# Attention scores two steps ahead of the value products, convolution on 128 rows, and one accumulator emptied at a time

**Profiler page.** One profiled execution on the slowest core, in us unless ns is written; L12 is line 12 of the kernel. 1 busy time (PEld: TensorE's weight loads), 2 busy tenths in 40 slices (PEclk: granted clock), 3 DMA queues, 4 the chain that ended last, 5 costly groups with the idle time before them and its releaser, 6 DMA issues.

```text
span 3464.3 us, 52232 instructions; the slowest of 8 cores (3453.9 to 3464.3 us)
## 1 busy us (share of the span) xinstructions
PE 3162.1 (91%) x18596; PEld 1462.8 (42%) x18596; DVE 1352.4 (39%) x2656; ACT 1120.2 (32%) x1577; POOL 285.2 (8%) x329
## 2 busy tenths in 40 slices
PE   3899998887878999999999999989777799999998
PEld 1344443444433444444444444434333344444443
DVE  2232325464443343323253231536545333531315
ACT  3301015136774233010150101412676622501014
POOL 1000002031100000000010000122100000100001
PEclk8999999889999999999999999979899999999999
DMA  7535265224613213031311213241100222313012
GB/s 173 89 54 101 42 100 165 58 39 81 109 24 107 42 32 67 13 69 19 60 31 25 49 25 61 86 110 31 29 2 2 73 63 46 55 25 61 13 37 98
DMA packets 55960, 204.93 MB, mean 59 GB/s; under 512 B 7392, under 2 KB 13856, under 8 KB 41888
## 3 DMA queue, kind: packets, MB, share of 16 engines
q0 software_dynamic: 18624, 138.11, 22.6%
q1 hardware_dynamic: 37088, 63.48, 5.6%
HBM read 308.21 MB, written 25.17 MB: 96 GB/s over the span
## 4 chain that ended last, share of the span: by engine, by line
PE 79%; DVE 7%; ACT 4%; issue 4%; DMA 4%; SPq 1%; DVEq 1%; POOL 0%; ACTq 0%; POOLq 0%
PE ps L580 34%; PE ps L601 17%; PE ps L858 6%; PE ps L623 4%; PE ps L888 3%; ACT hT L1039 3%; PE ps L788 3%; PE ps L804 2%; PE ps L630 2%; DMA arena<-c_rope 2%; PE ps L872 2%; PE ps L865 2%; PE ps L557 1%; DVE arena L1296 1%; PE ps L691 1%
## 5 line engine op out<-in xcount | busy, mean ns | idle before, releaser
L580 PE MATMUL ps<-nT,arena 128*128 128x512 bf16 x5632 | 1226.5, 380 | 17.9 <-ACT nT L939 11.9
L580 PEld LDWEIGHTS ps<-nT,arena 128*128 128x128 bf16 x5632 | 550.7, 98 | 687.5 <-issue 32.5
L960 ACT ACTIVATE arena<-ps 128x512 f32<-128x512 f32 x352 | 209.2, 597 | 1336.9 <-PE ps L580 1333.2
L1131 DVE TENSOR_TENSOR arena<-arena,ps 128x512 bf16<-128x512 f32 x352 | 241.1, 687 | 961.2 <-PE ps L580 923.4
L601 PE MATMUL ps<-arena 128*128 128x512 bf16 x2816 | 611.7, 379 | 0.0
L1039 ACT ACTIVATE hT<-ps 128x1024 bf16<-128x1024 f32 (+1 forms) x424 | 413.9, 996 | 127.8 <-PE ps L788 79.9
L601 PEld LDWEIGHTS ps<-arena 128*128 128x128 bf16 x2816 | 275.3, 98 | 331.5
L1155 DVE SCALAR_TENSOR_TENSOR hT<-ps,der,hT 128x512 f32<-128x512 f32 x384 | 287.1, 749 | 282.9 <-PE ps L601 282.9
L788 PE MATMUL ps<-hT 128*128 128x512 bf16 x824 | 281.8, 402 | 10.9 <-DVE hT L1286 10.8
L804 PE MATMUL ps<-hT 128*128 128x65 bf16 x3296 | 176.5, 197 | 99.1 <-ACT hT L1039 56.8
L804 PEld LDWEIGHTS ps<-hT 128*128 128x128 bf16 x3296 | 139.5, 100 | 281.0 <-issue 270.5
(11 more groups left out here) (130 smaller groups left out, 2001.3 us busy)
## 6 DMA issues: line engine op xcount, KB each, us to landing
arena<-ffn_w_in POOLq DMA_DIRECT2D x44, 1024.0 KB, 8.7
arena<-ada_w POOLq DMA_DIRECT2D x36, 1024.0 KB, 10.3
arena<-ffn_w_out POOLq DMA_DIRECT2D x8, 2048.0 KB, 20.0
hold<-hT SPq DMA_DIRECT2D x8, 2048.0 KB, 7.5
hT<-hold SPq DMA_DIRECT2D x8, 2048.0 KB, 19.4
arena<-mix_gab POOLq DMA_DIRECT2D x16, 768.0 KB, 7.3
hT<-xT SPq DMA_DIRECT2D x4, 2048.0 KB, 28.3
outT<-hT SPq DMA_DIRECT2D x16, 512.0 KB, 2.8
```

The costliest lines, as they stand in the source:

```text
L580: m = e.matmul(PS(b + a), lhsT=sv[:, kc, a, cc * 128:(cc + 1) * 128], rhs=N_(kc, tb), start=(kc == 0), stop=(kc == 7))
L960: e.activation(out=sab[n % 3], in_=PS(2 * (n % 3)), func=AF.Silu).then_inc(*silu_ok.mark((l, i, c, tb)))
L1131: e.tensor_tensor(out=gbuf[:, c - c0, tb * 512:(tb + 1) * 512], in0=sab[n % 3], in1=PS(2 * (n % 3) + 1), op=ALU.mult).then_inc(*g_ok.mark(k))
```

**Timings so far.**

| what | before |
|---|---|
| median of the runs | 3489.69 us |
| the profiled execution's own time | 3465.9 us |
| its span, slowest core (all cores 3453.9 to 3464.3) | 3464.3 us |
| TensorE busy | 3162.1 us, 91% |
| VectorE busy | 1352.4 us, 39% |
| ScalarE busy | 1120.2 us, 32% |
| the chain that ended last: PE, DVE, ACT, issue, DMA | 79%, 7%, 4%, 4%, 4% |
| mean granted TensorE clock, core 4 | 0.964 |

**Computes.**

```python
def compress(t, j):                       # blocks of 32 tokens, every 16
    blk = t[:, win_idx] + pe[j][None, None, :, None, :]
    h = jax.nn.silu(jnp.einsum('bnlgd,ldf->bngf', blk, w1[j]))
    return h @ w2[j]
...
s_c = einsum('bsghd,bngd->bsghn', qr, kc) * scale        # 127 compressed keys
p_c = softmax(where(m_c, s_c, NEG)) * m_c
o_cmp = einsum('bsghn,bngd->bsghd', p_c, vc)
imp = einsum('bsgn,nj->bsgj', sum(p_c, axis=3), overlap) # 32 blocks of 64 keys
_, sel_idx = lax.top_k(imp, 16)
...
o_s = softmax(scores of the selected blocks) @ values
o_w = softmax(scores of the last 512 tokens) @ values
o = g[..., 0:1] * o_cmp + g[..., 1:2] * o_s + g[..., 2:3] * o_w
```

**Modification.** TensorE makes the scores of step i + 2 ahead of the value products of step i, with three buffers of exponentials instead of two. VectorE takes the window accumulator out behind its own last tile and the selected one at the row's end. The selection's transpose stands at place min(5, n - 3) of a row instead of min(6, n - 2). The modulation products are cut in quarters, one every second step. The convolution runs on 128 rows (two of a block's 32 tokens at once) and on both groups' columns; the shifted second half is copied by DMA, and its weights are loaded once instead of twice. The tables of the rotation come in four pieces, the first ahead of the last store of h; the order of the front's units is another; the gates are made from an exponential instead of a sigmoid; and the last transpose of attention stands in the merge. The core of the diff:

```diff
     mix_gab_d = dram("mix_gab", [2, 8, 128, 3072])
-    peT_d = dram("cmp_peT", [2, 64, 2, 32])
-    w1_d = dram("cmp_w1", [2, 64, 2 * 32 * 128])
+    peT_d = dram("cmp_peT", [2, 128, 2, 16])
...
-        cmpT = av(24 * KB, 8 * KB, BF16).rearrange("p (j t) -> p j t", j=2)
-        w1v = av(40 * KB, 16 * KB, BF16).rearrange("p (j l f) -> p j l f", j=2, l=32)
+
+        CW = S + 16
+        cmpX = av(24 * KB, 8 * CW, BF16).rearrange("p (j g t) -> p j g t", j=2, g=2)
+        w1v = av(41 * KB, 8 * KB, BF16).rearrange("p (j l f) -> p j l f", j=2, l=16)
...
-        pT = [hv((58 + 2 * i) * KB, 2 * KB) for i in range(2)]
+        pT = [hv((58 + 2 * i) * KB, 2 * KB) for i in range(2)] + [av(93 * KB, 2 * KB, BF16)]
...
-        MOD_ROW = 4
+        MOD0 = 16
+
+        def mod_row(n):
+
+            return STEPS[MOD0 + 2 * n][0] + 1
...
-        FRONT += [("bt",), ("conv", 0), ("rope", 4), ("comp", 0), ("V", 4), ("conv", 1), ("rope", 5), ("comp", 1), ("V", 5), ("V", 6), ("V", 7)]
-        for n in range(6, 12):
-            FRONT += [("rope", n), ("u", n - 6)]
-        FRONT += [("u", 6), ("u", 7)]
+        FRONT += [("bt",), ("conv", 0), ("rope", 4), ("comp", 0), ("V", 4), ("conv", 1), ("rope", 5), ("comp", 1), ("V", 5)]
+        FRONT += [("rope", 6), ("V", 6), ("rope", 7), ("V", 7)] + [("rope", n) for n in range(8, 12)] + [("u", i) for i in range(8)]
+        fillers = [("V", i) for i in range(8, 12)] + [("u", i) for i in range(8, 16)] + [("V", 12), None, ("V", 13), None]
         for tq in range(16):
-            FRONT += [("v", tq), ("u", tq + 8) if tq < 8 else ("V", tq)]
+            FRONT += [("v", tq)] + ([fillers[tq]] if fillers[tq] else [])
             if tq >= 2:
                 FRONT += [("sp", tq - 2)]
-        FRONT += [("sp", 14), ("sp", 15)]
+        FRONT += [("V", 14), ("sp", 14), ("V", 15), ("sp", 15)]
...
-                e.wait_ge(*fo_mm.after((l, 0, 14, 3, 7)))
-                for half in range(2):
-                    e.dma_start(out=w1v[half * 64:half * 64 + 64].rearrange("p j l f -> p (j l f)"),
-                                in_=w1_d[l]).then_inc(*d_cmpw.mark((l, half)))
+
+                e.wait_ge(*d_hout.after((l, 3)))
+                e.dma_start(out=w1v.rearrange("p j l f -> p (j l f)"), in_=w1_d[l]).then_inc(*d_cmpw.mark((l, 1)))
...
-                    n = r - MOD_ROW + 3
-                    if n >= 3 and n < len(later):
-                        ring_load(*later[n])
+                    while free and mod_row(4 * free[0] + 3) <= r + 1:
+                        ring_load(*later[free.pop(0) + 3])
...
+                    if tb == 3:
+                        e.wait_ge(*fo_mm.after((l, 0, 14, 3, 7)))
+                        e.dma_start(out=rope[:, :, 0:512], in_=rope_d[:, :, 0:512]).then_inc(*d_rope[0].mark(l))
...
-                e.dma_start(out=rope, in_=rope_d).then_inc(*d_rope.mark(l))
+                for tb in range(1, 4):
+                    cols = slice(tb * 512, (tb + 1) * 512)
+                    e.dma_start(out=rope[:, :, cols], in_=rope_d[:, :, cols]).then_inc(*d_rope[tb].mark(l))
...
+                e.wait_ge(*cmp_cp.after((l, 3, 1)))
+                for j in range(2):
+                    e.dma_start(out=cmpX[64:128, j, 0, 16:S], in_=cmpX[0:64, j, 0, 32:CW]).then_inc(*d_sh.mark((l, j, 0)))
+                    e.dma_start(out=cmpX[0:64, j, 1, 16:S], in_=cmpX[64:128, j, 1, 0:S - 16]).then_inc(*d_sh.mark((l, j, 1)))
...
+            def mod_part(s, fc):
+
+                key = ("mod", 1, s)
+                r = filled(key)
+                sv = slot_ap(r).rearrange("p (k f) -> p k f", k=8)
+                if fc == 0:
+                    e.wait_ge(*d_slot[r % 3].after(key))
+                    if s == 0:
+                        take(7)
+                m = mod_chunk(sv, s * 4 + fc, fc)
...
-                        for ll in range(32):
-                            m = e.matmul(PS(banks[0], 0, 128, 0, 1), lhsT=w1v[0:64, j, ll, :], rhs=peT[:, j, ll:ll + 1], start=(ll == 0), stop=(ll == 31))
+                            e.wait_ge(*d_sh.after((l, 1, 1)))
+                        for ll in range(16):
+                            m = e.matmul(PS(banks[0], 0, 128, 0, 1), lhsT=w1v[:, j, ll, :], rhs=peT[:, j, ll:ll + 1], start=(ll == 0), stop=(ll == 15))
                         m.then_inc(*conv_mm.mark((l, "pe", j)))
                         leave(banks[0], pe_ok, (l, j))
                         take(banks[1])
-                        take(banks[2])
-                        for ll in range(32):
+                        for ll in range(16):
+                            m = e.matmul(PS(banks[1], 0, 128, 0, 2 * NCMP), lhsT=w1v[:, j, ll, :],
+                                         rhs=cmpX[:, j, :, 16 + ll:16 + ll + 16 * (NCMP - 1) + 1:16], start=(ll == 0), stop=(ll == 15))
+                        m.then_inc(*conv_mm.mark((l, "h", j)))
+                        leave(banks[1], hc_ok, (l, j))
...
-                                         lhsT=pT[i % 2][:, j * 512 + hh * 128:j * 512 + (hh + 1) * 128], rhs=Vall[:, kt, vi, :],
+                                         lhsT=pT[i % 3][:, j * 512 + hh * 128:j * 512 + (hh + 1) * 128], rhs=Vall[:, kt, vi, :],
-                            leave(bacc, av_ok, (l, r))
+                            leave(bacc, av_ok, (l, r, br - 1))
...
-                cmp_qk(0)
                 for b in range(4):
                     take(b)
+                cmp_qk(0)
                 scores(0)
-                cmp_pv(0)
+                scores(1)
                 for i, (r, place, tiles) in enumerate(STEPS):
                     n = NROW[r]
-                    if i < LAST:
-                        scores(i + 1)
+                    if i + 2 <= LAST:
+                        scores(i + 2)
+                    if i == 0:
+                        cmp_pv(0)
                     if place == 0 and r < 31:
                         cmp_qk(r + 1)
                     values_of(i)
                     if r > 0 and place == min(1, n - 1):
-                        fin(r - 1)
+                        fin(l, r - 1)
                     if r < 31 and place == min(2, n - 1):
                         cmp_pv(r + 1)
-                    if r < 31 and ROWS[r + 1][1] >= FIRST_SEL and place == min(6, n - 2):
+                    if r < 31 and ROWS[r + 1][1] >= FIRST_SEL and place == min(5, n - 3):
                         sel_t(r + 1)
-                    if place == n - 1 and r >= MOD_ROW and steps:
-                        mod(*steps.pop(0))
-                fin(31)
+                    if steps and i >= MOD0 and (i - MOD0) % 2 == 0:
+                        mod_part(*steps[0])
+                        steps.pop(0)
...
+                            fin(l, 31)
...
-                        e.activation(out=cmpT[:, j, tb * 512:(tb + 1) * 512], in_=PS(banks[0]), func=AF.Copy).then_inc(*cmp_cp.mark((l, tb, j)))
+                        e.activation(out=cmpX[0:64, j, 0, 16 + tb * 512:16 + (tb + 1) * 512], in_=PS(banks[0], 0, 64), func=AF.Copy)
+                        e.activation(out=cmpX[64:128, j, 1, tb * 512:(tb + 1) * 512], in_=PS(banks[0], 64, 128), func=AF.Copy).then_inc(*cmp_cp.mark((l, tb, j)))
...
-                e.activation(out=gates, in_=gates, func=AF.Sigmoid).then_inc(*ga_ok.mark(l))
+                e.activation(out=gates, in_=gates, func=AF.Exp, scale=-1.0).then_inc(*ga_ok.mark(l))
...
-                    if i >= 2:
-                        e.wait_ge(*pv_mm.after((l, i - 2)))
-                    e.activation(out=pT[i % 2][:, 0:n * 512], in_=psum[:, i % 2 * 1024:i % 2 * 1024 + n * 512], func=AF.Exp,
+                    if i >= 3:
+                        e.wait_ge(*pv_mm.after((l, i - 3)))
+                    e.activation(out=pT[i % 3][:, 0:n * 512], in_=psum[:, i % 2 * 1024:i % 2 * 1024 + n * 512], func=AF.Exp,
...
-                        e.wait_ge(*d_rope.after(l))
...
+                    if n < 4:
+                        e.wait_ge(*d_rope[n].after(l))
...
-                def branches(r):
+                def branch(r, b):
 
                     g, qt = ROWS[r]
-                    ba4 = psum[:, 4 * 512:6 * 512].rearrange("p (b h c) -> p b h c", b=2, h=4)
-                    e.wait_ge(*pv_mm.after((l, ROW0[r] + NROW[r] - 1)))
-                    step(e.reciprocal(out=rdb[:].unsqueeze(3), in_=ba4[:, :, :, 64:65]), ("ard", r))
-                    step(e.tensor_tensor(out=cfb[:], in0=gates[:, qt, g, :, 1:3].rearrange("p h b -> p b h"), in1=rdb[:], op=ALU.mult), ("acf", r))
-                    e.tensor_tensor(out=atmp, in0=ba4[:, :, :, 0:64], in1=cfb[:].unsqueeze(3).broadcast_to([128, 2, 4, 64]),
-                                    op=ALU.mult).then_inc(*av_ok.mark((l, r)))
-                    e.wait_ge(*av_ok.after((l, r)))
-                    e.wait_ge(*six_ok.after((l, "ya", r)))
-                    step(e.tensor_tensor(out=yatok[r % 2], in0=yatok[r % 2], in1=atmp[:, 1], op=ALU.add), ("ayt", r))
```

(80 more changed lines are left out.)

38 lines of the change are left out of this document (13 added, 25 removed).

**Predicted.** In attention no engine was taken as full, ScalarE as busiest (226 of 311 us in layer 2), idling on waits exchanged with TensorE. Gains of 41 + 55 + 24 + 5 = 125 us off 3466 gave 3340 us, range 3280 to 3415.

**After the run.** Run time went up by 3.2%.

| what | before | after |
|---|---|---|
| median of five runs | 3468.68 us | 3595.81 us |
| the profiled execution's span, slowest core | 3464.3 us | 3573.5 us |
| TensorE, VectorE, ScalarE busy | 91%, 39%, 32% | 89%, 39%, 31% |
| granted TensorE clock, attention of layer 1, of layer 2 | 0.91, 0.93 | 0.83, 0.84 |

The kernel became slower: after over before is 1.0321, with a 95% interval of 1.0265 to 1.0376.

What follows compares the result with a forecast made beforehand.

Steps and rivals of the forecast that it cites:

- The modulation products: Layer 1's attention: 17.3 us behind whole rows; spread between steps they hide in TensorE's slack, layer 1 gaining 55 us.
- the price of the selection's chain: Attention: compressed value product to selection's transpose, 5.0 us; transpose comes before it ends, leaving ScalarE 1 to 2 us idle in 15 rows.
- two finished tiles: Attention: scores two steps ahead leave ScalarE a finished tile whenever it ends one; the case against calls this two tiles in hand.
- The gain of the lookahead: Attention: scores two steps ahead fill ScalarE's waits; layer 2 takes 270 us instead of 311, gaining 41, layer 1 gains 55.
- the busiest engine: Layer 2's attention: ScalarE is busiest, 226 us of 311, no engine full; about 226 us of it stays.
- The value products' waits: Layer 2's attention: TensorE idles 52.4 us for exponentials and accumulators; the row-end wait of about 0.8 us should nearly vanish.
- The rest, front and merge: Outside attention: 12 us a layer from the front, 24 in all, and 5 us for the merge's start.
- The convolution's products: Front: 128 products of 64 rows become 32 of 128 rows and twice the columns, about 9 of 15.1 us, twice.
- The wait for the rotation: Front: the wait of 11.2 us for rotation and its tables falls by about half, as the tables come in quarters.
- consecutive rotations: Front: rotations without products between them take some of the gain back, leaving 12 us a layer.
- The case against: Attention and front: delayed selection chain and late modulation tiles stall TensorE, rotations give the front's gain back; ends near 3440 us.
- late modulation tiles: Attention, part of the case against: with the delayed selection chain they stall TensorE longer than two tiles in hand cover.

**Why the prediction was wrong.**

The forecast was 125 us faster; the kernel became 109 us slower in the profiled execution. The main cause of the measured outcome is the selection of the next row's blocks: TensorE meets the selection's transpose, in its own fixed order, before VectorE has finished the chain that feeds it, and stands for 3.8 us on average in each of 32 rows, 121.6 us in all against 22.2 us before. Without the selection the changed kernel took 3408 us instead of 3575, the kernel before 3424 instead of 3466: the change made the selection 125 us dearer, which is more than the whole loss. Counted by rows of the attention, the rows in which a selection runs took 114 us longer, and without the selection none of it was left (313.7 us changed, 313.6 before); the short rows, which have no selection, took 27 us longer, and 29 with the selection left out; and the rest of the kernel took 32 us less.

**The failed step: the price of the selection's chain.** The prediction named it, and allowed 1 to 2 us of ScalarE idle in each of 15 rows of a layer; two finished tiles were to be in hand. In one row of layer 2, followed in the timeline, ScalarE idled 5.17 us and TensorE stood for 3.62. Three terms were mis-sized.
- The chain, from the compressed value product to the transpose, took 5.0 us before and 6.8 now, for the window accumulator's 1.6 us stand ahead of it on VectorE. The prediction saw this work there and gave it no time. (In the row followed the last 0.6 us of the wait were for bank 6, which the transpose takes and VectorE empties behind the selection.) With this work moved behind the selection, and nothing else, the kernel took 3506 us, 69 us less, and the wait fell from 121.6 to 71.6 us.
- The time for it shrank: scores two steps ahead need the selection a step earlier, and the steps in between are shorter (from the timelines, about 1.0 us a tile in this row, 1.2 in a row of before). With scores one step ahead and the transpose a place later the kernel took 3492 us, 83 us less.
- The cover was not two tiles. When TensorE began to wait, ScalarE had 0.9 us of its last tile left; and when the transpose had come, 2.5 us passed before ScalarE's next exponential began, for the next scores are those of the new row and wait for the copied selection.

The Trainium skill ("PSUM — Partial Sum Buffer", "Engine vs sequencer instructions") says that matmuls start and complete in program order. The trace agrees: the scores and value products behind the transpose begin only after the 3.62 us wait.

**The gain of the lookahead, forecast at 41 us in layer 2 and 55 in layer 1, was not there even without the selection.** The wait that ate it was put at nothing. The prediction did not see that the next row's compressed scores stood behind the scores two steps on, which wait for an exponential, while ScalarE takes the compressed exponential ahead of the row's second tile. Without the selection ScalarE waited 128.5 us for them (65.6 us in the kernel before without the selection), and the two attention stretches took 562.8 us against 533.7, 29 us more, all of it in the short rows. With these products moved ahead of the lookahead as well, and without selection, the attention took 511.7 us: of the 96 us forecast 22 were reached, 41 us less in the long rows and 19 more in the short ones, where the compressed scores still wait for their bank. That kernel took 3364 us, 60 us less than the kernel before without selection; the other 38 us came outside attention. With the selection in place the same move gave 32 us (3543 us). The prediction also took ScalarE for the busiest engine, with 226 of 311 us; by the engines' busy times TensorE was busier in layer 2's attention, 223.2 against 211.9 of 299 us.

**The value products' waits vanished as forecast, but a part of them only moved.** The 52.4 us that they waited in layer 2's attention became 0.0. The 24.5 us for accumulators went for good: with the scores one step ahead again, TensorE waited 6 us for them over the whole kernel, 36.6 before the change. The 25.1 us for exponentials turned into 49.5 us ahead of the scores, which need the banks that the exponentials read.

**The modulation products caused no wait in attention, before or after,** though they were busy 25.5 us in pieces instead of 17.3. They were to bring 14 us more in layer 1 than in layer 2; layer 1's attention took 9.5 us longer than layer 2's before and 5.0 after, so at most about 4.5 us came of it.

**The rest, front and merge, forecast at 29 us, came to 32, but not for the reasons given: that the sum fits is luck.** The convolution's products gave nothing: 32 products of 254 columns kept TensorE 14.9 us, 128 of 127 columns 15.1 us, where 6 us had been forecast. The wait for the rotation, which was to fall by half, became 12.6 us in layer 2 (11.2 before) and 16.9 in layer 1 (11.4); that consecutive rotations gave back what the split tables brought is argued, not shown. Other waits of the front vanished: 7.4 and 5.9 us of the token products for weights and rotations, and 3.7 us in each layer ahead of the convolution. No run took the front's parts one by one, so how its 32 us divide stays open.

**The clock followed the waits, as far as the runs show.** TensorE's granted clock in the attention stretches fell from 0.91 and 0.93 to 0.83 and 0.84, a mix of its two levels of 1.2 and 2.4 GHz. In the kernel without selection and with the compressed scores moved ahead it was 0.93 and 0.94, with the same order of scores two steps ahead. In the row of the timeline it was 1.00 from 2776.0 to 2780.9 us, ahead of the 3.62 us wait, 0.50 from 2786.0 to 2788.4, behind it, and 0.98 after that; eight value products of the same shape took 0.41 us ahead of the wait and 0.64 behind it. With the selection left out and nothing moved it was 0.89 in both stretches. How much of the loss the lower clock took by itself was not separated.

The case against, as the prediction put it ("the selection chain, delayed by the extra VectorE work," with late modulation tiles, stalls "TensorE longer than the two tiles in hand cover"), was the right mechanism at the wrong price: it was to end near 3440 us, and the kernel took 3575. Late modulation tiles had no part in it. What was not tried: all three moves together, and the transpose at the latest possible place alone.

**What to carry to other kernels.**

A deeper lookahead does not only fill waits: everything that the furthest-ahead product needs is due that much earlier, and the steps that used to hide its making get shorter at the same time. So list each side chain with its start, its length and its new deadline in steps of the new, faster pace, and on the engine that makes it put nothing ahead of it that could come later. And where two engines share an order, look for small products that now stand behind one that waits, as the compressed scores did here: ScalarE's wait for them grew from 68.4 to 143.3 us with the change, and 128.5 us of it stayed when the selection was left out.

**What the runs showed of the hardware.**

The convolution's products read every 16th bf16 element of a row, 32 bytes apart. The timeline of TensorE in the changed kernel (layer 2's front) shows 32 contiguous products of 512 columns and, later, 16 products of 254 such columns:

```profile
2300.95 7.07 PE L657 MATMUL ps<-nT,arena 128*128 128x512 bf16 x32
...
2358.31 7.46 PE L723 MATMUL ps<-arena 128*128 128x254 bf16 x16
```

and that of the kernel before 64 products of 127 columns on half the rows, those of the two groups side by side:

```profile
2313.41 7.53 PE L691 MATMUL ps<-arena 64*128 64x127 bf16 x64 [1.83 <-DVE hT L1189]
```

7.46 us over 16 x 254 columns are 1.8 ns a column, while the 32 contiguous products took 7.07 us, 0.43 ns a column. Before, 64 products took 7.53 us: either the two groups of 64 rows ran at once, at 1.85 ns a column, or a product on 64 rows took 0.93 ns a column; no run tells the two apart. Either way the 128 rows gained nothing. That the stride is the reason is argued, not shown: no run read the same columns contiguously. The Trainium skill ("SBUF — State Buffer", "Door 1: The DMA port swizzle (why `[64,N]` ≈ `[32,N]`)") says that steps of more than 8 bf16 elements leave the 16-byte line with each access and pay for it; the 1.8 ns agree with that in direction.
